# A scratch region that begins 128 bytes later, with the block at its end on a multiple of 128 columns

## The diff under test

The region starts 32 float32 columns (128 bytes in each partition) later, because an unused tensor of that size is allocated ahead of it. `NORM_AT` goes from 25732 - 2051 = 23681 to 23680 = 185 x 128. The size of the region, the order of the instructions and their shapes stay.

```diff
-NORM_AT = ARENA - 2051
+NORM_AT = 23680
...
         sml = sb("sml", 72)
+        sb("arena_pad", 32)
         a0 = nc.sbuf_base
         arena = sb("arena", ARENA)
```

## What the kernel has to compute

```python
def rms_norm(x, g):
    xf = x.astype(F32)
    y = xf * lax.rsqrt(jnp.mean(xf * xf, axis=-1, keepdims=True) + NORM_EPS)
    return (y * g.astype(F32)).astype(x.dtype)

def conv_glu_ffn(xn, w_up, conv_w, conv_b, w_down):
    u, gt = split_cols(xn @ w_up, (D_FF, D_FF))
    u = causal_dwconv(u, conv_w, conv_b)
    return (jax.nn.silu(u) * gt) @ w_down
```

## The kernel as it stood

| | before |
|---|---|
| median of three runs | 3118.85 us (3117.98 to 3119.93) |
| span of the profiled execution | 3114.6 us |
| TensorE busy with matmuls (PE) | 3014.8 us, 97% |
| VectorE (DVE), ScalarE (ACT), GpSimd (POOL) busy | 1737.4, 1273.3, 319.5 us |
| mean granted TensorE clock | 0.991 |
| chain that ended last | PE 87%, of it matmuls of line 189: 86% of the span; DVE 6%, ACT 5% |
| matmuls of 512 columns with `split` moving (with whi, wlo) | 2304 and 1152 |
| matmuls of 256 columns with `split` moving (split weights whi, split sums, wlo) | 640, 840 and 320 |
| VectorE's `arena<-hT,par,arena`, 128x512 (products of the norm, in the block) | 72, 751 ns each |
| VectorE's `arena<-arena,par`, 128x512 (elsewhere in the region) | 142, 751 ns each |

### Profiler output for the unedited kernel

How to read it: one execution, slowest core, us unless ns; L and a number is a source line. 1 busy time by engine, 2 the same in 40 slices (tenths; PEclk the granted TensorE clock), 3 DMA queues, 4 the chain that set the end, 5 groups by cost and what they waited for, 6 DMA issues and landing times.

```text
span 3114.6 us, 41482 instructions
## 1 busy us (share of the span) xinstructions
PE 3014.8 (97%) x17696; PEld 2468.0 (79%) x17696; DVE 1737.4 (56%) x2154; ACT 1273.3 (41%) x1702; POOL 319.5 (10%) x285
## 2 busy tenths in 40 slices
PE   8988889999999999999999998999999999999999
PEld 6876678778888766778887775689998888878998
DVE  6445454647544775546543745676666453566665
ACT  5433343434322564433322545543444333344442
POOL 1010001000000100000000200124310000013340
PEclk9999999999999999999999999999999999999999
DMA  5341023223332311323332330133332222233331
GB/s 185 112 112 29 29 73 126 98 75 92 101 88 79 115 54 54 108 68 95 97 91 87 93 88 27 55 95 99 109 105 92 85 88 95 69 87 102 103 105 65
DMA packets 340104, 274.89 MB, mean 88 GB/s; under 512 B 28768, under 2 KB 308832, under 8 KB 339408
## 3 DMA queue, kind: packets, MB, share of 16 engines
q1 hardware_dynamic: 335552, 252.83, 27.2%
q0 software_dynamic: 4368, 19.41, 1.8%
HBM read 263.83 MB, written 8.39 MB: 87 GB/s over the span
## 4 chain that ended last, share of the span: by engine, by line
PE 87%; DVE 6%; ACT 5%; issue 2%; POOL 0%; DMA 0%; DVEq 0%; SPq 0%; ACTq 0%; POOLq 0%
PE ps L189 86%; ACT arena L203 2%; DVE arena L212 1%; ACT whi L206 1%; DVE arena L220 1%; DVE wlo L212 1%; PE ps L192 1%; DVE hT L212 1%; ACT L203 0%; DVE sml L229 0%; POOL arena L212 0%; ACT arena L206 0%; DVE xlo L220 0%; DVE split L212 0%; DVE arena L223 0%
## 5 line engine op out<-in xcount | busy, mean ns | idle before, releaser
L189 PE MATMUL ps<-split,whi 128*128 128x512 f32 (+1 forms) x3008 | 900.7, 377 | 14.0 <-DVE split L212 6.1
L212 DVE TENSOR_TENSOR wlo<-wraw,whi 128x2048 fp32r<-128x2048 f32 (+5 forms) x261 | 562.4, 2157 | 491.2 <-ACT whi L206 490.9
L189 PE MATMUL ps<-xhi,whi 128*128 128x512 f32 (+2 forms) x2040 | 764.2, 380 | 16.5 <-DVE xlo L212 7.0
L189 PE MATMUL ps<-xhi,wlo 128*128 128x512 f32 (+2 forms) x1984 | 742.0, 374 | 0.0
L189 PE MATMUL ps<-xlo,whi 128*128 128x512 f32 (+2 forms) x1944 | 729.9, 376 | 0.0
L189 PEld LDWEIGHTS ps<-split,whi 128*128 128x128 f32 x3008 | 548.7, 188 | 142.3 <-issue 24.5
L206 ACT ACTIVATE whi<-wraw 128x2048 fp32r<-128x2048 f32 (+5 forms) x261 | 457.2, 1755 | 349.7 <-PE ps L189 245.5
L189 PE MATMUL ps<-split,wlo 128*128 128x512 f32 (+1 forms) x1504 | 559.6, 372 | 0.0
L189 PEld LDWEIGHTS ps<-xhi,whi 128*128 128x128 f32 (+1 forms) x2040 | 380.6, 188 | 100.1 <-issue 14.6
L189 PEld LDWEIGHTS ps<-xhi,wlo 128*128 128x128 f32 (+1 forms) x1984 | 373.6, 188 | 69.6 <-issue 5.1
L189 PEld LDWEIGHTS ps<-xlo,whi 128*128 128x128 f32 (+1 forms) x1944 | 365.9, 188 | 68.2
(11 more groups left out here) (132 smaller groups left out, 2430.9 us busy)
## 6 DMA issues: line engine op xcount, KB each, us to landing
wraw<-in_ffn_w_up SPq DMA_DIRECT2D x128, 512.0 KB, 5.2
wraw<-in_odd_w_in SPq DMA_DIRECT2D x24, 1024.0 KB, 5.1
wraw<-in_ffn_w_gate SPq DMA_DIRECT2D x44, 512.0 KB, 4.0
wraw<-in_ffn_w_down SPq DMA_DIRECT2D x20, 1024.0 KB, 5.1
wraw<-in_ffn_w_down SPq DMA_DIRECT2D x24, 768.0 KB, 4.4
wraw<-in_xattn_wkv SPq DMA_DIRECT2D x16, 1024.0 KB, 5.6
wraw<-in_xattn_wq SPq DMA_DIRECT2D x8, 1024.0 KB, 5.3
wraw<-in_xattn_wo SPq DMA_DIRECT2D x8, 1024.0 KB, 5.2
```

The costliest lines, as they stand in the source:

```text
L189: return self.e.matmul(out, lhsT, rhs, start=start, stop=stop, skip_group_check=True)
L212: return self.e.tensor_tensor(out, a, b, op)
```

## Expected

The prediction took TensorE, busy for 97% of the span, to bound the kernel. It summed -1.3 us from the third quarter sums and a little of the rest to 3116 us, with a range from 3094 to 3124 us.

## Measured

The kernel now needs 0.53% less time.

The kernel takes 3101.97 us (median of four runs, 3100.67 to 3103.74) against 3118.41 us before: a ratio of 0.9947, 95% interval 0.9932 to 0.9961, or 16.4 us less. The profiled execution's span goes from 3114.6 to 3098.9 us, 15.7 us less. TensorE is busy 17.0 us less, and no other engine's busy time moves by more than 4 us.

The account below looks back on a forecast made before the run.

Parts of the forecast that it names:

- the change pays only where an address sets the pace of TensorE: Only operands move, so gains come only at instructions TensorE waits for or runs; VectorE's squares should give nothing.
- The 1.3 us from the third quarter sums: Moving the block off odd column 23681 saves 0.04 us on each of 32 products in two stages, 1.3 us.
- the row compared with: Twelve 256-column matmuls of the quarter at an even offset, 1.43 us, set against the third quarter's 1.47 us.
- The gap between 233 ns for streams from the region and 226 ns for `xhi`: If 128 bytes closed it, 3456 region matmuls would gain 0.007 us each, 24 us; about one chance in five.
- contention in the stage: Rival explanation of the 0.233 against 0.226 us pace of 512-column matmuls, leaving the full 24 us one chance in five.
- The way to the slower side: Other region operands land where the odd block was; 3456 + 1416 matmuls pay 16 us more, to 3135 us; chance 0.12.

## Review

### Why the prediction was right in its range and wrong about the likeliest cause

The predicted likeliest time was 3116 us, in a range from 3094 to 3124 us; the kernel took 3101.97 us against 3118.41 us, a ratio of 0.9947 (0.9932 to 0.9961). The outcome that it held likeliest, within 0.2%, did not come; a gain of over 0.2%, given 0.31, did. The range held because its lower end left room for an effect that the prediction saw, priced and thought unlikely; the 3116 us within it, 14 us off, came from another cause.

**The main cause.** TensorE, 97% busy with matmuls, streams one operand of a matmul from SBUF while weights are loaded beside it (its weight loads are busy for 79% of the same span). A matmul of 512 columns whose stream and weights start a multiple of 256 bytes apart (in step) is mostly followed by the next after 226 or 227 ns; one whose distance is 128 or 64 bytes off such a multiple (out of step), after some 232 ns, in the first folded stage by turns 229 and 237 or 238. The weight slots start 128 bytes past a multiple of 256; the scratch region started at a multiple, out of step with them, and the 128 bytes of padding put it in step: its 3456 matmuls of 512 columns filled 817.6 instead of 837.1 us, 19.5 us less. With the padding in front of the weight slots instead, so that the region lay at the very address of the changed kernel but out of step with its weights again, and `xhi` and `xlo` too, the kernel took 3140.05 us; with everything moved by another 128 bytes, so that all distances stayed, 3103.16 us. So the distance is the cause and not an address by itself.

**That the change pays only where an address sets the pace of TensorE** held. The VectorE products into the block at the end took 751 ns before and after, and of no engine but TensorE did the busy time move by more than 4 us.

**The 1.3 us from the third quarter sums** were named as the likeliest gain. The size was right: with the block alone moved to column 23680 the 32 products fell from 47.1 to 45.7 us. It is too little to be seen in the time, whose ratio was 0.9996 (0.9986 to 1.0005). In the changed kernel they fell to 46.1 us, while those of the fourth quarter, with the same weight slots, rose from 45.6 to 46.1 us. That the size came out owes something to luck, since the row compared with, at 1.43 us, had other weights: sums that lie in the region themselves.

**The gap between 233 ns for streams from the region and 226 ns for `xhi`** was seen and priced at 24 us if it closed, with one chance in five. This is the step that failed: not the price but its chance. It was set aside because 256-column matmuls from the region were no slower than those of `xhi`, and contention in the stage was allowed as an explanation. The price was near (19.5 us measured; the prediction took 7 ns per matmul, the whole trace gave 5.6). The doubt was wrong on both grounds. Contention with the work of other engines would hardly give spaces of 229 and 237 or 238 ns by turns for up to 190 matmuls in a row, and the instructions and their order were the same where moving addresses alone closed the gap for the region and opened it for `xhi`. And the 256-column rows were not evidence against it. By half of 226 ns, twelve would take 1.36 us, and the rows had 1.43 and 1.47; `xhi`'s own 256-column matmuls go at 120 ns, 1.44 us for twelve. Above all, out of step, 256 columns are not slower in the mean: with the block alone moved, all but 12 of the 640 from the region with `whi` scattered from 112 to 124 ns, and the 640 filled 78.0 us, and in the changed kernel, nearly all at an even 120 ns, 78.5 us. The shape in which the cost shows, 512 columns, had to be judged by itself.

**The way to the slower side**, that the new start puts other operands of the region at a poorer place, did not happen, since what matters is the distance to the weights, and the new one is that of `xhi`.

The Trainium skill, in "TensorE: Matmul & The Clock Gate", section "Step-by-step: what each phase is for", gives TensorE two independent read ports of SBUF, one for the streaming operand and one for the weights. The runs here do not speak against two ports, but they show that the place of the weights can set the pace of the stream: with the weights moved by 128 bytes and the streams left where they were, 4968 matmuls took 5.0 ns more each, in the mean. The Trainium skill, in "SBUF — State Buffer", section "Operand start alignment", says where a 4-byte operand may start and says that this is about legality and not about speed; the case agrees, as the odd column 23681 is legal, and the pace followed a coarser rule.

What stays open is the mechanism behind the 256 bytes, and why a part of the matmuls in step (435 of the 3456 after the change) still lay between 228 and 245 ns. That the weights of the next matmul and the stream of the current one meet in the same part of the memory is argued from the pattern and not shown. Nor was any distance tried below 64 bytes for the 512-column streams, and the runs do not tell apart the weights that a matmul uses from those loaded beside it, since all weight slots lie alike.

### What to carry to other kernels

Where TensorE is the bound and streams from buffers of its own against weights in slots of their own, lay both at the same offset modulo 256 bytes per partition: tables and small vectors allocated in between (here 405 and 72 columns) shift what follows. Read the starts of consecutive matmuls one by one: an even 227 ns against an alternation such as 229 and 238 ns, in stages whose inputs were long ready, told here of operands out of step, and two groups of the same shape with a mean differing by 5 ns are a reason to compare their addresses. A trial costs one unused tensor. Before a difference between two single executions is put down to an address, look at the granted clock of the stretch.

### What the runs showed of the hardware that was not expected

Out of step is not always worse. Matmuls of 256 columns go at an even 120 ns in step; from the region with `whi` at 128 bytes off they scatter, with a median of 119 to 121 ns, and with the region started 64 bytes later instead of 128 their median is 117 ns: 640 (with `whi`) and 320 (with `wlo`) of them took 2.7 and 1.2 us less than in the kernel before.

Most of this, 3.2 us, came from the third quarter's 32 products: twelve matmuls took 1473 ns in the median with the odd column before, 1427 ns with the block alone moved to column 23680, 1440 ns in step after, and 1372 ns with the start 64 bytes later. In that last kernel the fourth quarter's twelve, as far out of step with the same weight slots, took 1416 ns. So at 256 columns the distance modulo 256 does not fix the pace by itself; what else does was not followed.

Where the region gives the weights and a weight slot of 256 columns streams, 64 matmuls with `wlo` streaming took 128.2 ns from start to start before and 119.7 ns after. This looks like an address and is the clock. In the execution before, TensorE waited 2.06 us for VectorE's low halves of the weights, until 160.36 us, and soon after the granted clock fell to half, the lower of its two levels (1.2 GHz); 15 matmuls of 256 columns then took 213 or 214 ns each instead of some 120. In the execution after, the like wait took 2.00 us and the clock stayed full. One stretch of both (us, TensorE busy and matmuls, granted clock, DMA share, GB/s), before and after:

```profile
160.90:164.30 3.40, 3.40 (x18) 0.50 0.83 268
```

```profile
160.90:164.30 3.40, 3.40 (x30) 1.00 0.92 315
```

With the block alone moved, as far out of step as before, the clock stayed full there, and the 64 matmuls took 118.8 ns.
